# A hybrid decoder step on one core: the prologue computes only the first norm's modulation, and the gate's conditions move into layer 0's projection stage

**Trace summary.** The page is one execution under the profiler, slowest core; times in us unless marked ns, Lnnn a source line. Parts: engine busy times, 40 slices in busy tenths (PEclk is TensorE's granted clock), DMA queues, the critical chain, the costliest instruction groups (busy, mean ns, idle before and its releaser), DMA issues. The chain is left out here.

```text
span 2961.6 us, 48195 instructions
## 1 busy us (share of the span) xinstructions
PE 2787.0 (94%) x20428; PEld 2573.6 (87%) x20428; DVE 1193.2 (40%) x2073; ACT 656.2 (22%) x1124; POOL 429.4 (15%) x424
## 2 busy tenths in 40 slices
PE   5899988879999999999999999788899999999998
PEld 2799974559999999999999999555799999999998
DVE  2635523344632332423355354233564234242344
ACT  2425313331211111000133442233231000000011
POOL 0100103341000000000101000243401000000010
PEclk9999988889999999999999999789899999999999
DMA  7330047652122222111224101777312111111111
GB/s 279 143 110 29 30 160 269 233 177 77 53 86 86 86 86 79 50 50 44 64 93 130 51 29 59 240 261 240 113 35 79 60 48 44 50 51 50 43 58 66
DMA packets 98760, 295.36 MB, mean 100 GB/s; under 512 B 19413, under 2 KB 24406, under 8 KB 96098
## 3 DMA queue, kind: packets, MB, share of 16 engines
q1 hardware_dynamic: 98386, 291.49, 29.2%
q0 software_dynamic: 160, 0.79, 0.1%
HBM read 269.61 MB, written 22.63 MB: 99 GB/s over the span
## 5 line engine op out<-in xcount | busy, mean ns | idle before, releaser
L438 PE MATMUL PS<-hH,whi 128*128 128x352 f32 x1632 | 534.9, 328 | 11.5 <-DVE wlo L431 8.5
L438 PE MATMUL PS<-hL,whi 128*128 128x352 f32 x1632 | 526.0, 322 | 0.0
L438 PE MATMUL PS<-hH,wlo 128*128 128x352 f32 x1632 | 525.6, 322 | 0.0
L438 PE MATMUL PS<-aH,whi 128*128 128x352 f32 x1344 | 439.4, 327 | 9.2 <-DVE aL L386 9.1
L438 PE MATMUL PS<-aL,whi 128*128 128x352 f32 x1344 | 432.5, 322 | 0.0
L438 PE MATMUL PS<-aH,wlo 128*128 128x352 f32 x1344 | 432.1, 322 | 0.0
L426 POOL CAST whi<-raw 128x1024 fp32r<-128x1024 f32 x162 | 170.1, 1051 | 1728.2 <-PE PS L438 1336.9
L438 PEld LDWEIGHTS PS<-hH,whi 128*128 128x128 f32 x1632 | 308.5, 189 | 19.4 <-DVE wlo L431 8.7
L438 PEld LDWEIGHTS PS<-hL,whi 128*128 128x128 f32 x1632 | 309.0, 189 | 0.0
L438 PEld LDWEIGHTS PS<-hH,wlo 128*128 128x128 f32 x1632 | 308.3, 189 | 0.0
L771 PE MATMUL PS<-aH,whi 128*128 128x352 f32 x912 | 303.6, 333 | 1.9 <-ACT F L967 1.9
(11 more groups left out here) (350 smaller groups left out, 3880.0 us busy)
## 6 DMA issues: line engine op xcount, KB each, us to landing
KVp<-kv SPq DMA_DIRECT2D x256, 384.0 KB, 4.3
raw<-w_ff SPq DMA_DIRECT2D x128, 512.0 KB, 3.5
raw<-w_in SPq DMA_DIRECT2D x42, 512.0 KB, 3.5
wad_single<-w_ada SPq DMA_DIRECT2D x40, 512.0 KB, 3.5
wad<-w_ada SPq DMA_DIRECT2D x32, 512.0 KB, 5.3
wada<-w_first SPq DMA_DIRECT2D x12, 1024.0 KB, 8.7
x_spill<-x SPq DMA_DIRECT2D x2, 4224.0 KB, 14.3
raw<-w_out SPq DMA_DIRECT2D x16, 512.0 KB, 4.3
```

The source lines that it names most:

```text
L438: last = nc.tensor.matmul(PS[:, 3 * p + part, 0:CW], w[:, k, :], a[:, k, part * CW:(part + 1) * CW], start=k == 0 and w is wh and a is hig ...
```

**Timings so far.**

- median of 3 runs: 2965.57 us (2957.83 to 2969.03)
- profiled execution, its own time: 2963.39 us
- its span in the trace: 2961.6 us
- granted TensorE clock, mean: 0.966
- PE busy: 2787.0 us (94%)
- DVE, ACT, POOL busy: 1193.2, 656.2, 429.4 us
- DMA: 295.36 MB, mean 100 GB/s

**Computes.**

```python
def trunk_layer(l, x, c, samp, W):
    mod = jax.nn.silu(c.astype(f32)) @ w_ada[l].astype(f32) + b_ada[l].astype(f32)
    sh1, sc1, g1, sh2, sc2, g2 = jnp.split(mod[:, None, :], 6, axis=-1)
    h = (rmsnorm(x, g_norm1[l]) * (1.0 + sc1) + sh1).astype(x.dtype)
    p = (h @ w_in[l] + b_in[l]).astype(f32)
    ...                              # mLSTM heads, pooling, forgetting attention
    x = (x + g1 * mix).astype(x.dtype)
    h2 = (rmsnorm(x, g_norm2[l]) * (1.0 + sc2) + sh2).astype(x.dtype)
    ff = jnp.square(jax.nn.relu(h2 @ w_up[l])) @ w_down[l]
    x = (x + g2 * ff).astype(x.dtype)
```

**Change tried.** The prologue takes eight blocks instead of twelve (the scale's four first, then the shift's), through four buffers that now lie elsewhere. Its loads stand in another order: the input in two halves early, the first two panels of layer 0 and its parameters among them, the stores of the page sums and two small loads last. The squares, their sum, the root, the reciprocal, its spread and the splits of the first two panels are done in the prologue. Layer 0's projection stage computes 24 conditions instead of 16, in eight groups of three; the first eight are the gate's, read as halves of 256-column blocks. Layer 1 is as before. The helper functions from `sum_squares` to `add_residual` are moved up in the file unchanged, but for `invert`, which is gone.

```diff
-    wada = [tile(f"wada{s}", [P, KT, 256], W0 + 8192 * s) for s in range(3)]
+    wada = [tile(f"wada{s}", [P, KT, 256], aL0 + 8192 * s) for s in range(4)]
...
-    i_in, i_con, i_cond, i_sig, i_cs = (sem(f"start_{n}") for n in ("loaded", "constants", "conditions", "sigmoid", "silu"))
-    i_pg, i_seg, i_scan, i_off, i_sum, i_out, i_suf = (sem(f"start_{n}") for n in ("pages", "segments", "scanned", "offsets", "sums", "sums_out", "suffix"))
+    i_in, i_x, i_con, i_cond, i_sig, i_cs = (sem(f"start_{n}") for n in ("loaded", "rows_in", "constants", "conditions", "sigmoid", "silu"))
+    i_seg, i_scan, i_off, i_sum, i_out, i_suf = (sem(f"start_{n}") for n in ("segments", "scanned", "offsets", "sums", "sums_out", "suffix"))
     i_g = [sem(f"start_gathered{l}") for l in range(LAYERS)]
-    a_loaded = [sem(f"start_ada{s}") for s in range(3)]
+    a_loaded = [sem(f"start_ada{s}") for s in range(4)]
...
-    BLOCKS = 12
...
+    BLOCKS = 2 * KT // 2
+    first = len(sems)
+    i_norm.update(norm("norm1", ROOTS))
+    i_par = sem("in_parameters")
+    i_w, first_load, first_high, first_low = stream("in", lambda n: w_in[n:n + 1])
+    TURN = [BLOCKS // 2 + i for i in range(BLOCKS // 2)] + list(range(BLOCKS // 2))
+    SUMMED_AT, SPREAD_AT = 6, 7
+    OFFSETS_AT = {2: 0, 3: 1}
     with nc.Block() as block:
         @block.sync
         def _(sp):
             def ada(i):
-                if i >= 3:
-                    sp.wait_ge(a_done, i - 2)
-                sp.dma_start(wada[i % 3][:], w_first[i]).then_inc(a_loaded[i % 3], 16)
+                if i >= 4:
+                    sp.wait_ge(a_done, i - 3)
+                sp.dma_start(wada[i % 4][:], w_first[TURN[i]]).then_inc(a_loaded[i % 4], 16)
+
+            def sums_out(l):
+                sp.wait_ge(i_sum, l + 1)
+                for q in range(4):
+                    sp.dma_start(past_sums[l, 8 * q:8 * q + HC].rearrange("h b (n s) -> (b n) h s", s=PG), Glf[l][q::4]).then_inc(i_out, 16)
             sp.dma_start(cs[:], cT).then_inc(i_cond, 16)
             with nc.allow_non_contiguous_dma(reason="one page a partition"):
-                sp.dma_start(pcol[:], pages.rearrange("a n -> n a")).then_inc(i_pg, 16)
+                sp.dma_start(pcol[:], pages.rearrange("a n -> n a")).then_inc(i_cond, 16)
             ada(0)
             sp.dma_start(con[:], consts).then_inc(i_con, 16)
             sp.dma_start(nxt[:], first_params).then_inc(i_con, 16)
             ada(1)
+            for half in range(2):
+                k = slice(KT // 2 * half, KT // 2 * (half + 1))
+                sp.dma_start(x[:, k, :], xT[:, k, :]).then_inc(i_x, 16)
+            sp.dma_start(suf[:], suffix).then_inc(i_suf, 16)
             ada(2)
-            sp.dma_start(suf[:], suffix).then_inc(i_suf, 16)
-            sp.dma_start(gfin[:], g_final).then_inc(i_in, 16)
-            sp.dma_start(ptab[:], pages).then_inc(i_in, 16)
-            sp.dma_start(x[:], xT).then_inc(i_in, 16)
-            for i in range(3, 8):
-                ada(i)
+            ada(3)
             sp.wait_ge(i_seg, 3)
             for l in range(LAYERS):
                 for q in range(4):
                     sp.dma_start(past_sums[l, 8 * q + HC:8 * q + 8].rearrange("r b n -> r (b n)"), none[:]).then_inc(i_out, 16)
+            ada(4)
+            ada(5)
+            ada(6)
+            for n in range(2):
+                first_load(sp, n)
+            ada(7)
+            sp.dma_start(par[:], params[0]).then_inc(i_par, 16)
             for l in range(LAYERS):
-                sp.wait_ge(i_sum, l + 1)
-                for q in range(4):
-                    sp.dma_start(past_sums[l, 8 * q:8 * q + HC].rearrange("h b (n s) -> (b n) h s", s=PG), Glf[l][q::4]).then_inc(i_out, 16)
-            for i in range(8, BLOCKS):
-                ada(i)
-            sp.wait_ge(i_in, 48)
+                sums_out(l)
+            sp.dma_start(gfin[:], g_final).then_inc(i_in, 16)
+            sp.dma_start(ptab[:], pages).then_inc(i_in, 16)
+            sp.wait_ge(i_in, 32)
             sp.wait_ge(i_out, 16 * 8 * LAYERS)
 
         @block.gpsimd
         def _(pool):
             nc.gpsimd.memset(seg[:], 1.0).then_inc(i_seg, 1)
             nc.gpsimd.memset(none[:], 0.0).then_inc(i_seg, 1)
-            pool.wait_ge(i_pg, 16)
+            pool.wait_ge(i_cond, 32)
             for l in range(LAYERS):
                 pool.indirect_dma_start(out=Glf[l][:].rearrange("p h n -> p (h n)"), out_offset=None, in_=lfT,
                                         in_offset=bass.IndirectOffsetOnAxis(ap=pcol[:], axis=0),
                                         element_offset=l * pages_n * HP).then_inc(i_g[l], 16)
+            for n in range(2):
+                first_high(pool, n)
 
         @block.scalar
         def _(act):
-            act.wait_ge(i_cond, 16)
+            act.wait_ge(i_cond, 32)
             nc.scalar.activation(sig[:], cs[:].rearrange("p a b -> p (a b)"), ACT.Sigmoid).then_inc(i_sig, 1)
             for i in range(BLOCKS):
                 act.wait_ge(a_done, i + 1)
                 if i >= 2:
                     act.wait_ge(a_folded, i - 1)
                 nc.scalar.activation(first_rows[i % 2][:], PS[:, i % 2, 0:256], ACT.Copy).then_inc(a_taken, 1)
-                if i == BLOCKS - KT:
-                    act.wait_ge(i_in, 48)
-                if i >= BLOCKS - KT:
-                    square(act, i_norm, i - BLOCKS + KT, ss, sq_last)
+                if i == SUMMED_AT:
+                    root(act, i_norm)
+                if 2 <= i <= 5:
+                    act.wait_ge(i_x, 16 if i <= 3 else 32)
+                    for j in (2 * i - 4, 2 * i - 3):
+                        square(act, i_norm, j, ss, sq_last)
 
         @block.tensor
         def _(pe):
             def rows(i):
-                pe.wait_ge(a_loaded[i % 3], 16 * (i // 3) + 16)
+                pe.wait_ge(a_loaded[i % 4], 16 * (i // 4) + 16)
                 if i >= 2:
                     pe.wait_ge(a_taken, i - 1)
                 for k in range(KT):
                     q = k % 4
-                    last = nc.tensor.matmul(PS[32 * q:32 * q + 32, i % 2, 0:256], cw[:, k, :], wada[i % 3][:, k, :],
+                    last = nc.tensor.matmul(PS[32 * q:32 * q + 32, i % 2, 0:256], cw[:, k, :], wada[i % 4][:, k, :],
                                             start=k < 4, stop=k >= 4, skip_group_check=True)
                 last.then_inc(a_done, 1)
 
@@ -286,14 +471,22 @@
                 if l == 0:
                     pe.wait_ge(i_suf, 16)
                 pe.wait_ge(i_scan, l + 1)
-                nc.tensor.matmul(PS[:, 4 + l, 0:HC], suf[:], Glf[l][:, :, PG - 1], start=True, stop=True).then_inc(i_off, 1)
+                nc.tensor.matmul(PS[:, 4, 8 * l:8 * l + HC], suf[:], Glf[l][:, :, PG - 1], start=True, stop=True).then_inc(i_off, 1)
             pe.wait_ge(a_padded, 2)
             for i in range(BLOCKS):
                 rows(i)
                 if i >= 1:
                     fold(i - 1)
-                if 4 <= i < 4 + LAYERS:
-                    offsets(i - 4)
+                if i in OFFSETS_AT:
+                    if OFFSETS_AT[i]:
+                        pe.wait_ge(i_sum, OFFSETS_AT[i])
+                    offsets(OFFSETS_AT[i])
+                if i == SUMMED_AT:
+                    pe.wait_ge(i_norm["added"], KT - 2)
+                    pe.wait_ge(i_norm["squared"], KT)
+                    sum_squares(pe, i_norm, ss, sq_last[(KT - 1) % 2])
+                if i == SPREAD_AT:
+                    spread_roots(pe, i_norm)
             fold(BLOCKS - 1)
 
         @block.vector
@@ -315,190 +508,29 @@
             dve.wait_ge(i_con, 32)
             for i in range(BLOCKS):
                 dve.wait_ge(a_folded, i + 1)
-                b = nxt[:, NEXT["b_ada"]][:, 2 * i:2 * i + 2].rearrange("p (a o) -> p a o", o=1).to_broadcast([P, 2, 9])
-                nc.vector.tensor_tensor(mod[:, 2 * i:2 * i + 2, :], PS[:, 2 + i % 2, 0:32].rearrange("p (a n) -> p a n", a=2)[:, :, 0:9], b, ALU.add)\
+                at = 2 * TURN[i]
+                b = nxt[:, NEXT["b_ada"]][:, at:at + 2].rearrange("p (a o) -> p a o", o=1).to_broadcast([P, 2, 9])
+                nc.vector.tensor_tensor(mod[:, at:at + 2, :], PS[:, 2 + i % 2, 0:32].rearrange("p (a n) -> p a n", a=2)[:, :, 0:9], b, ALU.add)\
                     .then_inc(a_moved, 1)
-                if 4 <= i < 4 + LAYERS:
-                    l = i - 4
+                if i in OFFSETS_AT:
+                    l = OFFSETS_AT[i]
                     dve.wait_ge(i_off, l + 1)
-                    o = PS[:, 4 + l, 0:HC].rearrange("p (h o) -> p h o", o=1).to_broadcast([P, HC, PG])
+                    o = PS[:, 4, 8 * l:8 * l + HC].rearrange("p (h o) -> p h o", o=1).to_broadcast([P, HC, PG])
                     nc.vector.tensor_tensor(Glf[l][:], Glf[l][:], o, ALU.add).then_inc(i_sum, 1)
-                if i >= BLOCKS - KT:
-                    add_square(dve, i_norm, i - BLOCKS + KT, ss, sq_last)
+                if 2 <= i <= 5:
```

(165 more changed lines are left out.)

111 lines of the change are left out of this document (94 added, 17 removed).

**Predicted.** Prologue bound by its weight blocks, then the norm's chain with PE idle: opening minus 21, first scaling minus 11, given back 6 for conditions and 1 or 2 for copies; net about minus 24, 2942 us, range 2930 to 2957.

**Outcome.** Run time stayed within half a per cent, down by 0.23%.

The changed kernel took 2955.49 us (median of 20 runs, 2944.03 to 2963.88); the kernel before, timed beside it, 2961.01 us (20 runs, 2955.95 to 2969.03). The ratio is 0.9977, 95% interval 0.9968 to 0.9986: faster, but by 0.23%: 7 us by the ratio, 5.5 by the medians, of the 24 forecast. The profiled execution of the changed kernel, 2944.03 us with a span of 2942.2 us, was the fastest of its twenty, so the two first traces differ by 19.4 us, much more than the medians do.

The account below looks back on a forecast made before the run.

Parts of the forecast that it names:

- the 24 forecast: Whole kernel: net gain of about 24 us, to 2942 us; faster by over 0.5% given chance 0.78.
- the 31 to 32 forecast: Layer 0's first projection matmul: near 57 us instead of 88.28, from the opening 21 and the first scaling 11 earlier.
- 7 to 8 were forecast: Layer 0's projection stage: given back 6 us for eight more conditions and 1 or 2 us for copies between evictions.
- when the prologue ends: Prologue: last block at 40 to 42 us, then rows, spread and folds; projection stage opens near 49 instead of 69.8.
- the hole in the traffic: Prologue loads, 37.5 to 50 us, behind the page-sum stores: issuing blocks ahead of them removes about 10 us.
- The price of the eight extra conditions: Layer 0's projection stage: one condition costs 0.75 us in rows and folds, eight cost 6 us.
- The strongest way to a slower kernel: Gate columns in 512-byte runs: panels 5 us late at eight groups, 40 us lost, about 2981; slower by over 0.5%: 0.04.
- what the forecast had set aside for copies: Layer 0's projection stage: 1 or 2 us more for copies between evictions.

**Why the gain was 7 us and not 24.**

**The cause, outright.** The projection's first panel moved forward by 19 us, not by the 31 to 32 forecast, because the prologue ended at 61.8 us instead of near 49: eight small stores of zeros made the fifth block land 8 us late, and the norm's chain and the last blocks' own work took 13 us behind the last landing. Of that lead the projection stage took some 9 us, where 7 to 8 were forecast, so 8 to 12 us were left at its end (426.2 and 425.3 us in two traces of before; 414.2, 416.9 and 415.7 in three of the change). The medians then differ by 5.5 us. What is between the two is not shown; the stages whose length wanders from execution to execution are the attentions.

**The step that failed: when the prologue ends.** The forecast put the last block at 40 to 42 us, took 7 to 9 us of work behind it, and so opened the next stage near 49. Both terms were too small. The first does not follow from its own parts either: 64.6 us less 10 for four blocks, less 10 for the hole in the traffic, plus 2.5 for two weight panels is 47.

- *The last block landed at 48.9 us, not at 40 to 42.* The forecast priced traffic by its bytes at 423 GB/s and so took all 16 DMA engines as equally loaded. Eight stores of zeros, each of 2 partitions of 16 KB, stand ahead of the fifth block; they carry 256 KB in all, which at that rate is 0.6 us, but the fifth block landed 10.5 us after the fourth, where its neighbours were 2.5 us apart, and from 41 us on only one to five tenths of the engines were busy. The trace has the stores' 16 packets of 16 KB: they run two at a time from 27.7 to 35.8 us, and these 8 us are the step. With the same zeros stored from 16 partitions the fifth block's rows started at 33.8 us instead of 39.0, the last block landed at 43.1, the stage opened 4.2 us earlier and the kernel took 2950.00 us instead of 2955.49. In the kernel before the same packets run from 38.0 to 46.0 us, inside the hole in the traffic that the forecast gave to the stores of the page sums alone, and ahead of the last four of twelve blocks. The change moved them forward, ahead of the last four of eight. The Trainium skill, in "DMA: Bandwidth & Descriptors", section "Why a DMA increments its semaphore by 16 and not by 1", says that a DMA runs on the largest number of engines up to 16 that divides the slowest dimension of both its access patterns, and that for a DMA issued by SyncE these are the lowest-numbered ones. For a slowest dimension of 2 that makes two engines. The trace agrees, with packets two at a time and 55 GB/s again and again between 41 and 46 us where full slices have 420, and so does the run with 16 partitions; which two engines they were, the traces don't show.
- *Behind the last block stood 13 us, not 7 to 9.* The norm's chain was hung behind the last blocks: squares two by two behind the blocks' copies on ScalarE, their sum, after a wait of 3.2 us for the last of them, at 51.13 us ahead of the last block's rows, reciprocal at 55.98 only after the seventh block's fold, spread at 57.98 ahead of the last fold. With only the squares moved ahead the first scaling came 2.7 us earlier and the median was 2952.04 us; with the sum, root, reciprocal and spread moved ahead as well it came 5.2 us earlier and the median was 2949.79 us, beside 2955.35 for the change.
- *Both mended, the opening still stood at 54.6 us, not 49.* What remains is work that the forecast did not count as serial. The sixth, seventh and eighth block had landed at 34.3, 36.8 and 43.4 us, but TensorE came to them only at 42.98, 45.80 and 48.62 us, 2.82 us a block (rows, and the fold of the block before); then came the last folds, the two splits of 2.35 us together and the barrier. No run takes this work apart. The kernel took 2943.27 us, 0.9941 of before (0.9926 to 0.9956). That this is near the 2942 of the forecast is in part luck, as the opening was still 5.6 us late. Of the 12 us under the change 7.2 are the opening, and 4 to 7 are left at the end of layer 0's projection (409.9 us); in its trace the attentions took 454.3 us together, which is at the short end.

**What held.** From the opening to the first panel the forecast had 8 us and the trace has 6.8: the root, the reciprocal, the spread and the splits did leave that stretch, which was 17 us before. The price of the eight extra conditions was forecast at 6 us and is 5.8 (rows 8.1 to 12.0 us, folds 3.9 to 5.8). With all twelve blocks back in the prologue the first panel stood 12.0 us later, the stretch from there to the end of the projection took 341.1 us instead of 345.6 to 348.2, and the kernel 2957.68 us: the gates' move gains about twice what it costs and still shows as only 2 us in the medians, less than the intervals can tell apart.

**What did not happen.** The strongest way to a slower kernel, 512-byte loads that hold up the panels, is not in the trace: TensorE waited for no load between the first panel and the end of the projection, and this stretch was 341.1 us without the gate's loads and 345.6 to 348.2 with them: 4.5 to 7.1 us more, about the 5.8 of the conditions' own work.

**What was left out of the sum.** From the first panel to the end of the projection before took 337.9 and 338.2 us, and the kernel with the gates' blocks back in the prologue 341.1, though it does the same work there. One part is the clock. By the record, and where it has not begun by the spacing of the matmuls, this stretch had 10.3 and 10.6 us at half speed in the two traces of before, 11.1, 17.1 and 15.8 in the three of the change, and 13.4 with the gates back. A microsecond at half speed loses at most half a microsecond of TensorE's work, so the clock makes up to 0.3, 3.3 and 2.7 us of the change's 7.6, 10.1 and 8.9 us over before, and 1.5 of the 3.1 with the gates back (an estimate from these figures). Less that and the conditions' 5.8 us, 0.4 to 1.6 us are left, about what the forecast had set aside for copies; no run takes them apart.

**What stays open.** The change leads by 10 us on average at the end of layer 0's projection, and by 5.5 us in the medians. The long stages between and behind the attentions agree within 2 us in all traces. The attentions, both layers together, took 458.6 and 457.4 us in two executions of before (2963.39 and 2960.04 us) and 453.0, 455.5 and 461.1 us in three of the change (2944.03, 2949.62 and 2956.41 us). Subtracting the stable stages from the medians gives an estimate of 457 us before and 462 for the change, so that some 4 to 5 us would be given back there; the traces of the change, which average less than before's, do not show it. That these stages follow the granted clock is seen (layer 1's: 233.4 us at a mean clock of 0.82, 227.3 at 0.85, same work). Whether the change draws the longer ones more often, and why it should, is not shown. Three variants of the change speak against a give-back as a rule: the opening 5.2 us earlier went with 5.6 us in the medians, 4.2 with 5.5, and 7.2 with 12. But only the last of these is clear of the scatter, and it is more than the opening can explain.

**What to carry to other kernels.**

Bytes over bandwidth is a price for transfers that spread over all DMA engines. Here eight stores of 32 KB, each from two partitions, were worth 0.6 us by their bytes and held up the 1 MB load behind them by 8. So look in the trace at the landing of each load in turn, for a step that its bytes don't explain. When a chain (sum, root, reciprocal, spread) is moved beside loads, put it in the wait in front of the late item, not behind the last one, and count the serial work per item behind the last landing. And before two single traces are compared, trace the same kernel twice: here the first pair differed by 19.4 us and the medians by 5.5.

**What the runs showed of the hardware.**

- The record of the granted clock can begin late. Before shows 1.00 for the stretch from 88 us, but its first record is at 92.1 us, and the matmuls tell another clock. The first panel's at 89 us, and the same form at 92.2 us:

```profile
89.01 0.49 PE L438 MATMUL PS<-aH,wlo 128*128 128x352 f32 x1
89.30 0.49 PE L438 MATMUL PS<-aH,whi 128*128 128x352 f32 x1
```

```profile
92.16 0.32 PE L438 MATMUL PS<-aL,whi 128*128 128x352 f32 x1
92.32 0.32 PE L438 MATMUL PS<-aH,wlo 128*128 128x352 f32 x1
```

  They start 0.29 us apart at first and 0.16 us apart later: the panel ran at the lower level (1.2 GHz) for its first 3.8 us and at the higher (2.4 GHz) afterwards. TensorE had been idle for 9.1 us ahead of it. The changed kernel's first panel is slow in the same way from 68.6 to 72.7 us, and there the record has it (0.5 from 59.0 to 72.7). So the mean clock of the two kernels, 0.968 over 23 runs of before and 0.964 over 20 of the change, may differ in part by what was recorded.
- Executions of the changed kernel spread more: 2944.03 to 2963.88 us, standard deviation 5.2 us, against 3.7 us for the 20 runs of before beside it. Of the 12.4 us between its fastest and its slowest trace 8.1 are in the two attention stages, 1.9 in layer 1's projection and 1.5 in layer 0's.
